# FFN up projections: two passes over the same weight tile become one matmul of 512 columns, and the halves are added afterwards

**Trace summary.** How to read it: one execution, slowest core, us unless ns; L and a number is a source line. 1 busy time by engine, 2 the same in 40 slices (tenths; PEclk the granted TensorE clock), 3 DMA queues, 4 the chain that set the end, 5 groups by cost and what they waited for, 6 DMA issues and landing times.

```text
span 2386.7 us, 35354 instructions
## 1 busy us (share of the span) xinstructions
PE 2074.2 (87%) x14130; PEld 1855.4 (78%) x14130; DVE 1576.3 (66%) x2487; ACT 1156.4 (48%) x1993; POOL 0.2 (0%) x4
## 2 busy tenths in 40 slices
PE   7729769998887899999999978499999998678998
PEld 7619659998865699889989855279998998267998
DVE  4467377775256677787767879668778773376555
ACT  4322046565245565666655633256566563355332
POOL 0000000000000000000000000000000000000000
PEclk9769679999878899999999989789999999779999
DMA  8200037635220476668844310048877882303552
GB/s 307 70 0 1 1 142 255 229 142 195 88 97 1 154 251 233 219 239 290 292 143 158 141 54 1 1 176 293 283 261 265 282 289 80 130 1 129 190 185 71
DMA packets 96531, 378.29 MB, mean 159 GB/s; under 512 B 5744, under 2 KB 5872, under 8 KB 95600
## 3 DMA queue, kind: packets, MB, share of 16 engines
q1 hardware_dynamic: 96368, 376.03, 44.8%
HBM read 374.96 MB, written 1.05 MB: 158 GB/s over the span
## 4 chain that ended last, share of the span: by engine, by line
PE 75%; DVE 19%; ACT 3%; issue 2%; DMA 0%; DVEq 0%; SPq 0%; ACTq 0%
PE psum L902 30%; PE psum L918 14%; PE psum L652 7%; PE psum L709 5%; DVE htok L1876 2%; PE psum L1149 2%; PE psum L646 2%; DVE buf L565 2%; PE psum L885 2%; PE psum L2295 1%; PE psum L1505 1%; PE psum L494 1%; PE psum L1749 1%; DVE buf L2075 1%; PE psum L1122 1%
## 5 line engine op out<-in xcount | busy, mean ns | idle before, releaser
L902 PEld LDWEIGHTS psum<-buf,buf 128*128 128x128 f32 x6048 | 741.9, 192 | 9.3
L902 PE MATMUL psum<-buf,buf 128*128 128x256 f32 x6048 | 745.7, 283 | 0.0
L918 PE MATMUL psum<-buf,buf 128*128 128x512 f32 x1584 | 383.6, 391 | 2.2 <-DVE buf L967 2.2
L918 PEld LDWEIGHTS psum<-buf,buf 128*128 128x128 f32 x1584 | 289.3, 188 | 57.8 <-DVE buf L967 3.0
L800 DVE TENSOR_TENSOR buf<-ring,buf 128x1024 fp32r<-128x1024 f32 x264 | 311.0, 1219 | 9.6 <-DVE modT L856 7.5
L794 ACT ACTIVATE buf<-ring 128x1024 fp32r<-128x1024 f32 x264 | 263.0, 1045 | 0.0
L652 PE MATMUL psum<-buf,buf 128*128 128x256 f32 x2064 | 255.0, 284 | 9.2 <-DVE buf L565 9.1
L652 PEld LDWEIGHTS psum<-buf,buf 128*128 128x128 f32 x2064 | 249.3, 192 | 14.6 <-DVE buf L565 14.6
L565 DVE TENSOR_TENSOR buf<-ring,buf 128x1024 fp32r<-128x1024 f32 x132 | 161.2, 1224 | 126.5 <-ACT buf L559 117.6
L816 DVE TENSOR_TENSOR buf<-ring,buf 128x1024 fp32r<-128x1024 f32 x132 | 161.7, 1225 | 86.4 <-ACT buf L811 86.4
L811 ACT ACTIVATE buf<-ring 128x1024 fp32r<-128x1024 f32 x132 | 139.4, 1056 | 87.7 <-PE psum L918 85.1
(11 more groups left out here) (317 smaller groups left out, 2279.8 us busy)
## 6 DMA issues: line engine op xcount, KB each, us to landing
ring<-in_w_ffn SPq DMA_DIRECT2D x88, 1536.0 KB, 6.7
buf<-in_w_mod SPq DMA_DIRECT2D x144, 512.0 KB, 4.6
ring<-in_w_conv SPq DMA_DIRECT2D x44, 1536.0 KB, 6.6
ring<-in_w_ssd_in SPq DMA_DIRECT2D x16, 1536.0 KB, 6.5
ring<-in_w_ns_in SPq DMA_DIRECT2D x9, 1536.0 KB, 6.5
ring<-in_w_hy_in SPq DMA_DIRECT2D x7, 1536.0 KB, 19.7
ring<-in_w_ssd_out SPq DMA_DIRECT2D x5, 1536.0 KB, 7.0
ring<-in_w_cmp SPq DMA_DIRECT2D x4, 1024.0 KB, 4.8
```

Of the source, the lines that this page charges most:

```text
L902: ins = E.matmul(b[:, g * T:(g + 1) * T], w[:, wa, g, k, :], h[:, ha, k, :], start=k + n_ == 0, stop=k == KC - 1 and n_ == 2)
L918: ins = E.matmul(acc[:, t, g * 512:(g + 1) * 512], hr[z][:, ha, t * P:(t + 1) * P], wd[z][:, wa, g * 512:(g + 1) * 512], start=j == 0 and ...
```

**Starting point.**

| | before |
|---|---|
| time, median of 3 runs | 2390.08 us |
| the profiled execution | 2388.49 us, its span 2386.7 us |
| TensorE matmuls, busy | 2074.2 us (87% of the span), 14130 instructions |
| VectorE, busy | 1576.3 us (66%) |
| ScalarE, busy | 1156.4 us (48%) |
| chain that ended last, by engine | PE 75%, DVE 19%, ACT 3% |
| chain that ended last, the up and the down matmuls of the FFNs | L902 30%, L918 14% |
| mean granted TensorE clock | 0.915 |

**Computes.**

```python
def conv_ffn(h, w_up, conv_w, conv_b, w_down):
    gate, val = jnp.split(h @ w_up, 2, axis=-1)
    gp = jnp.pad(gate, ((0, 0), (CONV_WIDTH - 1, 0), (0, 0)))
    conv = conv_b + gp[:, CONV_WIDTH - 1:] * conv_w[CONV_WIDTH - 1]
    for j in range(CONV_WIDTH - 1):
        conv = conv + gp[:, j:j + T] * conv_w[j]
    return (jax.nn.gelu(conv, approximate=True) * val) @ w_down

def swiglu(h, w_gate, w_up, w_down):
    return (jax.nn.silu(h @ w_gate) * (h @ w_up)) @ w_down

# in both blocks, around the mixers:
h = rms_norm(x, ffn_pre_g[layer])
x = x + rms_norm(conv_ffn(h, ...), ffn_post_g[layer])
...
x = x + 0.5 * mod[:, 2, 2][:, None, :] * swiglu(h, ffn_w_gate[i, 1], ffn_w_up[i, 1], ffn_w_down[i, 1])
```

**Patch.** The two passes that use the high part of the weights become one matmul of 512 columns: the high and the low part of h side by side, into the left and right half of a PSUM bank. The third pass (weight low x h high, 256 columns) adds to the left half. Gate and value each take a whole bank now, so a step fills two. `hidden` then begins with two new instructions: ScalarE copies the right halves (128 x 512 in all) into SBUF, and VectorE adds the left halves to them (128 x 512). The activation or convolution, and the product, read SBUF instead of PSUM; in the FFNs with a convolution ScalarE's copy of the gate into its padded buffer goes. The PSUM banks are free after the add instead of after the product.

```diff
@@ -752,13 +752,13 @@
             for n, c in enumerate(mods):
                 due[n * NF // len(mods)].append(c)
 
+            c3 = conv is not None
             sg = [htok_[:, q * T:(q + 1) * T] for q in range(2)]
-            cv = [htok_[:, (2 + q) * T:(3 + q) * T] for q in range(2)]
-            c3 = conv is not None
-            hf = [htok_[:, 4 * T:5 * T]] * 2 if c3 else cv
-            gp = [htok_[:, 5 * T + 4 + q * (T + 4):6 * T + 6 + q * (T + 4)] for q in range(2)]
-
-            slot, up_split, down_split, up, down, mult, hid, mod_in, mod_prod = {}, {}, {}, {}, {}, {}, {}, {}, {}
+            at = [2 * T + q * (2 * T + 4) for q in range(2)]
+            gp = [htok_[:, a:a + T + 4] for a in at]
+            both = [htok_[:, a + 2:a + 2 * T + 6].rearrange("p (g n) -> p g n", g=2)[:, :, 0:T] for a in at]
+
+            slot, up_split, down_split, up, down, taken, hid, mod_in, mod_prod = {}, {}, {}, {}, {}, {}, {}, {}, {}
 
             def weights(j):
                 slot[j] = load(src[j], 3)
@@ -881,26 +881,30 @@
                     for k in range(KC):
                         E.wait_ge(*h_pts[k])
                         for g in range(2):
-                            for n_, (wa, ha) in enumerate(PASSES):
-                                ins = E.matmul(bank(4 + 2 * g)[:, 0:T], w[:, wa, g, k, :], h[:, ha, k, :],
-                                               start=k + n_ == 0, stop=k == KC - 1 and n_ == 2)
+                            if k:
+                                E.matmul(bank(4 + g)[:, 0:T], w[:, 1, g, k, :], h[:, 0, k, :], start=False, stop=False)
+                            ins = E.matmul(bank(4 + g), w[:, 0, g, k, :], h[:, :, k, :], start=k == 0, stop=k == KC - 1)
+                            if k == 0:
+                                E.matmul(bank(4 + g)[:, 0:T], w[:, 1, g, k, :], h[:, 0, k, :], start=False, stop=False)
                     up[0] = pe.count(ins.then_inc(pe.sem, 1))
 
             def pe_up(j):
 
                 w = wu[j % 2].rearrange("p a (c k n) -> p a c k n", c=2, k=KC)
-                b = bank(4 + j % 2)
+                b = 4 + 2 * (j % 2)
 
                 @block.tensor
                 def _(_e):
                     if j >= 2:
-                        E.wait_ge(*mult[j - 2])
+                        E.wait_ge(*taken[j - 2])
                     for g in range(2):
                         E.wait_ge(*up_split[j, g])
                         for k in range(KC):
-                            for n_, (wa, ha) in enumerate(PASSES):
-                                ins = E.matmul(b[:, g * T:(g + 1) * T], w[:, wa, g, k, :], h[:, ha, k, :],
-                                               start=k + n_ == 0, stop=k == KC - 1 and n_ == 2)
+                            if k:
+                                E.matmul(bank(b + g)[:, 0:T], w[:, 1, g, k, :], h[:, 0, k, :], start=False, stop=False)
+                            ins = E.matmul(bank(b + g), w[:, 0, g, k, :], h[:, :, k, :], start=k == 0, stop=k == KC - 1)
+                            if k == 0:
+                                E.matmul(bank(b + g)[:, 0:T], w[:, 1, g, k, :], h[:, 0, k, :], start=False, stop=False)
                     up[j] = pe.count(ins.then_inc(pe.sem, 1))
 
             def pe_down(j, row_point):
@@ -927,26 +931,35 @@
             def hidden(j, step):
 
                 z = j % 2
-                gate_in = bank(4 + z)[:, 0:T]
-                value = bank(6)[:, 0:T] if j == 0 else bank(4 + z)[:, T:2 * T]
+                gate_in, value = both[z][:, 0, :], both[z][:, 1, :]
+                sums = banks(4 + 2 * z, 2).rearrange("p (g a n) -> p g a n", g=2, a=2)
+
+                @block.scalar
+                def _(_e):
+                    A.wait_ge(*up[j])
+                    Ring.p = act.count(A.activation(both[z], sums[:, :, 1, :], ACT.Copy).then_inc(act.sem, 1))
+
+                @block.vector
+                def _(_e):
+                    V.wait_ge(*Ring.p)
+                    taken[j] = dve.count(V.tensor_tensor(both[z], sums[:, :, 0, :], both[z], ALU.add).then_inc(dve.sem, 1))
                 if not c3:
                     @block.scalar
                     def _(_e):
-                        A.wait_ge(*up[j])
+                        A.wait_ge(*taken[j])
                         Ring.p = act.count(A.activation(sg[z], gate_in, ACT.Silu).then_inc(act.sem, 1))
                 else:
                     @block.scalar
                     def _(_e):
-                        A.wait_ge(*up[j])
-                        al(A.activation(gp[z][:, 2:T + 2], gate_in, ACT.Copy).then_inc(act.sem, 1))
-                        Ring.p = act.count(A.activation(cv[z], gp[z][:, 0:T], ACT.Identity, scale=one(f"conv_w{conv}0", j),
+                        A.wait_ge(*taken[j])
+                        Ring.p = act.count(A.activation(sg[z], gp[z][:, 0:T], ACT.Identity, scale=one(f"conv_w{conv}0", j),
                                                         bias=one(f"conv_b{conv}", j)).then_inc(act.sem, 1))
                     for tap in (1, 2):
                         @block.vector
                         def _(_e):
                             V.wait_ge(*Ring.p)
-                            Ring.p = dve.count(V.scalar_tensor_tensor(cv[z], gp[z][:, tap:tap + T], one(f"conv_w{conv}{tap}", j),
-                                                                      cv[z], ALU.mult, ALU.add).then_inc(dve.sem, 1))
+                            Ring.p = dve.count(V.scalar_tensor_tensor(sg[z], gp[z][:, tap:tap + T], one(f"conv_w{conv}{tap}", j),
+                                                                      sg[z], ALU.mult, ALU.add).then_inc(dve.sem, 1))
 
                     tapped = Ring.p
                     mod_products(step)
@@ -954,17 +967,17 @@
                     @block.scalar
                     def _(_e):
                         A.wait_ge(*tapped)
-                        Ring.p = act.count(A.activation(sg[z], cv[z], ACT.Gelu_apprx_tanh).then_inc(act.sem, 1))
+                        Ring.p = act.count(A.activation(sg[z], sg[z], ACT.Gelu_apprx_tanh).then_inc(act.sem, 1))
 
                 @block.vector
                 def _(_e):
                     V.wait_ge(*Ring.p)
-                    V.wait_ge(*up[j])
-                    mult[j] = vl(V.tensor_tensor(hf[z], sg[z], value, ALU.mult).then_inc(dve.sem, 1))
+                    V.wait_ge(*taken[j])
+                    vl(V.tensor_tensor(value, sg[z], value, ALU.mult).then_inc(dve.sem, 1))
                     if j >= 2:
                         V.wait_ge(*down[j - 2, 1])
-                    vl(V.tensor_copy(hr[z][:, 0, :], hf[z]).then_inc(dve.sem, 1))
-                    hid[j] = dve.count(V.tensor_tensor(hr[z][:, 1, :], hf[z], whole(hr[z][:, 0, :]),
+                    vl(V.tensor_copy(hr[z][:, 0, :], value).then_inc(dve.sem, 1))
+                    hid[j] = dve.count(V.tensor_tensor(hr[z][:, 1, :], value, whole(hr[z][:, 0, :]),
                                                        ALU.subtract).then_inc(dve.sem, 1))
 
             def run(h_pts, nxt):
```

**Estimate beforehand.** TensorE was taken to set the pace in the FFNs. 49 us from merged matmuls, less 5 at FFN ends and 11 in VectorE-bound steps, gave 33 us, so 2357 us, 8 times in 10 between 2332 and 2392.

**Effect.** Run time stayed within half a per cent, down by 0.24%.

With the change the kernel takes 2383.11 us (median of 20 runs, 2377.55 to 2389.28) against 2388.99 us before (20 runs): a ratio of 0.9976, 95% interval 0.9969 to 0.9983. It is faster by 0.24%, some 6 us, where 33 us were forecast.

What follows compares the result with a forecast made beforehand.

Steps and rivals of the forecast that it cites:

- the price of a matmul: Up matmuls in the FFNs: 122 ns per 256 columns, 221 per 512; merging saves 0.37 us a step, 49 us over 132 steps.
- That cost: Copy and add: some 5 us at the FFNs' last steps, plus 11 us in 110 steps of five FFNs with chunks.
- VectorE's load: VectorE's queue in FFN steps: 6.5 us before, 7.9 with the change, beside TensorE's 8.13; two-chunk steps bind now and then.
- The strongest way to the other side: Engines' mutual waits stretch 110 steps to 8.75 us instead of 8.50; only the last FFN gains; near 2415 us; slower 0.14.

**Why the prediction was wrong.**

**The direction was right, the size was not.** Forecast were 33 us, measured 5.9. That the time still lies between the 2332 and 2392 us of the forecast is due to the width of that range.

**The step that failed is the price of a matmul.** The prediction took 5.85 us for the 48 up matmuls and 2.65 us for the 12 down matmuls, so 122 ns for 256 columns and 221 for 512, 23 ns saved by each merge, 0.37 us a step and 49 us in all. These times were read from the starts of the weight loads (PEld), not of the matmuls. A load starts one matmul early, together with the matmul before the one that it serves: in the trace of before the first of 12 loads starts at 953.77 us and its matmul at 953.89, the first of the 48 loads after them at 956.42 and its matmul at 956.64. A run of 48 loads thus spans one matmul of 512 columns and 47 of 256 (229 + 47 x 119.8 ns = 5.86 us), and a run of 12 loads one of 256 and 11 of 512 (119.8 + 11 x 229 ns = 2.64 us). By the starts of the matmuls themselves the runs take 5.75 and 2.75 us: 119.8 and 229 ns, 10 ns saved by a merge, 0.19 us in a step of 8.50. A shift of 0.10 us in two numbers more than doubled the gain of a merge, and a step became 8.31 us, not 8.13. With the new matmuls alone, without copy and add, the kernel took 2367.6 us, 21.7 us less than before: that is what TensorE's part is worth.

**This is the main cause of the small outcome: TensorE gained 21.7 us and not 49, and the copy and the add took back 16 of them.** The copy and add cost 9.8 us by themselves (with the old matmuls and these two instructions the kernel took 2399.1 us), and in the two FFNs with a convolution another 6 us, as TensorE got ahead of a VectorE that could not follow: each of the two FFNs was 4.0 us shorter with the matmuls alone and 2.0 and 3.1 us longer with the copy and add alone, but 0.9 and 2.8 us longer with both.

**That cost was forecast at 16 us and came out at 16, but in other places, so the agreement is luck.** The prediction put 5 us at the ends of the FFNs and 11 us in steps bound by VectorE. In fact nearly every step after the first few of an FFN takes TensorE's 8.31 us. Some 14 us of the cost are at the ends: 0.7 to 0.8 us in each SiLU FFN, and in the convolution FFNs 3.2 and 4.1 us of longer waiting (4.30 and 5.17 in place of 1.10 us) plus 1.5 and 2.3 us for down matmuls at a lowered clock, which the prediction did not have at all (the granted clock there was 0.64 and 0.54 on the mean). A further 0.5 to 0.6 us is lost in the first step of three SiLU FFNs.

**VectorE's load: right in kind, misplaced.** The prediction reckoned 7.9 us of VectorE's time in a step of 8.13 on the mean and feared the steps with two side chunks. But in the SiLU FFNs, where these are, the hidden tile was ready 5 us ahead of need once the FFN ran. The tight ones are the convolution FFNs, with two more instructions for the taps: there VectorE's queue takes 8.31 us a step. Busy time alone does not tell them apart: over 18 steps of after, 149.6 us, VectorE was busy 132.39 us in the first SiLU FFN and only 126.92 in the first convolution FFN; there it also waits inside each step, 0.67 us of it for ScalarE's first tap. (The 6.5 us of load before the change were read over stretches that run past the ends of their FFNs, at 1011.92 and 1796.35 us; 18 whole steps of a convolution FFN, with 116.90 us busy of 153.00, give the same 6.5.) Without the side product in these two FFNs the changed kernel took 2374.8 us, and they ran 3.1 us faster than before instead of slower.

**The strongest way to the other side,** that the engines' waits for each other at the copy, the add and the activation stretch the steps of five FFNs to 8.75 us, did not come: nearly all steps took 8.31 us, the convolution FFNs lost 0.9 and 2.8 us, and the others gained.

**What to carry to other kernels.**

Price a matmul by the distance between starts of matmuls, over a run that begins and ends with them; in this trace the starts of weight loads run one matmul ahead, and where two shapes alternate that moves time from one to the other. Before VectorE's work is lengthened under a bound of TensorE, compare its step in the tightest stage, with its waits in the queue, with the new step of TensorE: once the two are equal, as here at 8.31 us, the lag that the stage begins with is paid at its end. There a longer wait of TensorE can cost twice, since the matmuls behind it may run at the lower clock (here 4.49 and 5.27 us in place of 3.04 and 3.02).

**What the runs showed of the hardware.**

- With a weight load of 128 columns before each fp32r matmul and the granted clock at 1.00, matmuls of 256 columns follow each other at 119.8 ns and of 512 at 229 ns (48 in 5.75 us, 12 in 2.75 us), and in alternation a pair takes 349 ns (5.59 us for 16). The rest per matmul that does not grow with the columns is 2 x 119.8 - 229 = 10.6 ns. The Trainium skill, "TensorE: Matmul & The Clock Gate", section "Back-to-back issue gap", gives N/2.4 + 2.5 ns for the gap of an isolated matmul, by which merging 132 x 16 pairs would gain about 5 us (an estimate from that page), and about 131 ns at 512 columns for a sustained stream of loads and matmuls. The fp32r matmuls of this case agree with neither: the merged matmuls gained 21.7 us, and 512 columns took 229 ns.
- A weight load starts with the matmul before its own: in a step of the kernel before, the first of 12 loads starts at 953.77 us, its matmul at 953.89, one matmul of 256 columns later. The Trainium skill, "TensorE: Matmul & The Clock Gate", section "Step-by-step: what each phase is for", says that the next tile's weights load while this tile's matmul runs; the trace agrees.
- The granted clock after a wait: at the end of the convolution FFNs, after 1.10 us without matmuls (before) and after 2.07 (the change without the side product there), the next 12 took 3.02 to 3.04 us (1.00); after 4.30 and 5.17 us (the change as it is) they took 4.49 and 5.27 (0.64 and 0.54). Not the wait's length alone decides: with the copy and the add put into the kernel before, TensorE waited 2.04 us at the end of the first convolution FFN, and the 12 matmuls then took 4.29 (0.67). The Trainium skill, "TensorE: Matmul & The Clock Gate", section "What's actually happening", states a clock of 1.2 GHz for an array that was idle and of 2.4 GHz for a busy one; the lowered stretches, each behind a wait, agree with that.
